# Gate and up products that read their moving columns as two halves woven together

### What does this kernel compute?

```python
D_FF = ((8 * D_MODEL // 3 + 127) // 128) * 128      # 2816, D_MODEL = 1024

def swiglu(h, w_gu, w_down):
    g, u = jnp.split(h @ w_gu, 2, axis=-1)
    return (jax.nn.silu(g) * u) @ w_down
```

### What was edited?

Each chunk number `j` gets a piece size. With size 0 nothing is different. With another size, the columns of the moving operands (the high and the low activations) and of the PSUM output are walked as a piece of the first half, a piece of the second half, the next piece of the first half, and so on. Operands and output have the same order, so each column of the product lands where it did. Chunks 0 and 1 of both halves keep size 0; chunks 2 and 3 have 4, 4 and 5 have 8, 6 and 7 have 16, 8 and 9 have 32, and chunk 10 has 64.

```diff
+            def woven(x, h, j):
+
+                piece = WEAVES[h * FT_HALF + j]
+                return x.rearrange("p (s b e) -> p b s e", s=2, e=piece) if piece else x
+
             def ffn(n, stagger, f=None):
...
                             for k in range(KT):
                                 w = wh[:, which * KT + k, :], wl[:, which * KT + k, :]
-                                ins = exact(B[b][:, :n], *w, hH[:, k, :n], hL[:, k, :n], k == 0, k == KT - 1)
+                                o, xh, xl = (woven(x, h, j) for x in (B[b][:, :n], hH[:, k, :n], hL[:, k, :n]))
+                                ins = exact(o, *w, xh, xl, k == 0, k == KT - 1)
...
+WEAVES = {h * FT_HALF + j: (0, 4, 8, 16, 32, 64)[j // 2] for h in range(2) for j in range(FT_HALF)}
```

### What did one profiled run look like?

The page is one execution under the profiler, slowest core; times in us unless marked ns, Lnnn a source line. Parts: engine busy times, 40 slices in busy tenths (PEclk is TensorE's granted clock), DMA queues, the critical chain, the costliest instruction groups (busy, mean ns, idle before and its releaser), DMA issues.

```text
span 2110.7 us, 32243 instructions
## 1 busy us (share of the span) xinstructions
PE 2023.9 (96%) x13718; PEld 1707.6 (81%) x13718; DVE 1396.9 (66%) x1826; ACT 676.9 (32%) x918; POOL 244.5 (12%) x286
## 2 busy tenths in 40 slices
PE   8999988887999999999999999999999999989998
PEld 7888985554888888886798888889888888868998
DVE  6887553333888599356579668738866874666565
ACT  6554421111421211245532112124211212464343
POOL 1000002321100010400121000031100104001000
PEclk9999999999999999999999999999999999999999
DMA  9646769999656565332136455435645544315674
GB/s 282 213 171 204 249 256 391 412 408 402 202 184 188 154 200 161 109 100 66 41 100 201 139 169 180 127 109 151 197 138 166 180 137 123 120 47 159 182 195 123
DMA packets 384124, 387.19 MB, mean 183 GB/s; under 512 B 18041, under 2 KB 351342, under 8 KB 371566
## 3 DMA queue, kind: packets, MB, share of 16 engines
q1 hardware_dynamic: 355438, 304.31, 44.5%
q0 software_dynamic: 27952, 79.77, 11.4%
q10 hardware_dynamic: 592, 1.05, 0.1%
HBM read 430.68 MB, written 1.05 MB: 205 GB/s over the span
## 4 chain that ended last, share of the span: by engine, by line
PE 79%; DVE 10%; DMA 7%; ACT 2%; issue 1%; POOL 1%; SPq 0%; DVEq 0%; POOLq 0%; ACTq 0%
PE B L2037 23%; PE B L2039 23%; PE B L2038 23%; DMA WB<-in_w 5%; PE B L2497 2%; DVE R L858 2%; PE B L2867 1%; DVE HF L1241 1%; PE B L2532 1%; PE B L2841 1%; DMA W<-in_w 1%; PE B L2852 1%; DVE hL L1229 1%; DVE LO0R L847 1%; DMA W<-in_w,ROWS 0%
## 5 line engine op out<-in xcount | busy, mean ns | idle before, releaser
L2037 PE MATMUL B<-hH,HI 128*128 128x512 f32 x992 | 388.3, 391 | 0.8 <-DVE LO L847 0.8
L2039 PE MATMUL B<-hH,LO 128*128 128x512 f32 x992 | 386.2, 389 | 0.0
L2038 PE MATMUL B<-hL,HI 128*128 128x512 f32 x992 | 386.0, 389 | 0.0
L935 DVE SCALAR_TENSOR_TENSOR MACC<-MADW,CS,MACC 128x1024 f32<-128x1024 f32 x224 | 277.4, 1279 | 7.9 <-DMA MADW<-in_ada_w 2.4
L1596 ACT ACTIVATE HI<-RAW 128x2048 fp32r<-128x2048 f32 (+3 forms) x112 | 181.6, 1621 | 199.7 <-PE B L2039 160.7
L1819 ACT ACTIVATE T<-B 128x512 f32<-128x512 f32 (+1 forms) x88 | 48.0, 545 | 596.3 <-PE B L2039 596.1
L847 DVE TENSOR_TENSOR LO<-RAW,HI 128x2048 fp32r<-128x2048 f32 (+3 forms) x112 | 215.0, 1920 | 16.1 <-ACT HI L1596 12.8
L2037 PEld LDWEIGHTS B<-hH,HI 128*128 128x128 f32 x992 | 186.2, 188 | 39.8 <-DVE LO L847 1.0
L2039 PEld LDWEIGHTS B<-hH,LO 128*128 128x128 f32 x992 | 186.2, 188 | 39.0
L2038 PEld LDWEIGHTS B<-hL,HI 128*128 128x128 f32 x992 | 186.3, 188 | 38.1
L1332 DVE SCALAR_TENSOR_TENSOR XC<-B,MOD,XC 128x256 f32<-128x256 f32 x136 | 60.6, 479 | 195.3 <-PE B L2039 195.1
(11 more groups left out here) (528 smaller groups left out, 4735.5 us busy)
## 6 DMA issues: line engine op xcount, KB each, us to landing
MADW<-in_ada_w POOLq DMA_DIRECT2D x128, 512.0 KB, 3.7
RAW<-in_ffn_w_gu SPq DMA_DIRECT2D x120, 512.0 KB, 5.1
W<-in_w SPq DMA_DIRECT2D x31, 1024.0 KB, 10.8
WB<-in_w SPq DMA_DIRECT2D x28, 1024.0 KB
WA<-in_w SPq DMA_DIRECT2D x17, 1024.0 KB, 10.4
RAW<-in_ffn_w_down SPq DMA_DIRECT2D x36, 384.0 KB, 3.7
RAW<-in_ffn_w_down SPq DMA_DIRECT2D x36, 320.0 KB, 4.2
WAHEAD<-in_w SPq DMA_DIRECT2D x11, 1024.0 KB, 14.7
```

The lines of the kernel that those rows point to most:

```text
L935: ins = V.scalar_tensor_tensor(MACC[:, v, :], MADW[n % 2][:], c, MACC[:, v, :], ALU.mult, ALU.add)
L2037: mm(o, wh, xh, start=first, stop=False, **more)
L2038: mm(o, wh, xl, start=False, stop=False, **more)
L2039: return mm(o, wl, xh, start=False, stop=last, **more)
```

### How fast was the old version?

| what | value |
|---|---|
| median of 2 runs | 2115.51 us (2115.43 to 2115.58) |
| span of the profiled execution | 2110.7 us |
| TensorE matmul busy (PE) | 2023.9 us, 96% |
| TensorE weight load busy (PEld) | 1707.6 us, 81% |
| VectorE busy (DVE) | 1396.9 us, 66% |
| ScalarE busy (ACT) | 676.9 us, 32% |
| mean granted TensorE clock | 0.989 |

### Did it help?

Change in run time: +2.1%.

With the change the kernel took 2158.63 us (2158.62 to 2158.64, two runs), against 2115.51 us before: 43.1 us more. The ratio is 1.0209, with a 95% interval from 1.0179 to 1.0238, so it is slower beyond doubt, by just about 2%.

The account below looks back on a forecast made before the run. The prediction took TensorE streaming as the bound where the change acts: 588 us plus 98 us of woven matmuls, 686 us in all, expected unchanged. With nothing added it forecast 2116 us, 8 in 10 between 2098 and 2195 us.

Parts of the forecast that it names:

- TensorE's stream bounds the woven stretches, so any change of cadence lands on the end in full: Gate and up stretches: TensorE busy all 80 us, other engines ahead; changed cadence in 686 us of woven matmuls reaches the end.
- The pattern is walked at the old cadence, since even the smallest piece is four neighbouring elements: Woven feed-forward matmuls: still 227 ns per 512 columns and 113 ns per 256, so no change, 2116 us.
- The mild variant: Woven matmuls: per 512 columns, pieces of 4 cost 40 ns more (27 us), of 8 13 ns (9 us); 2152 us.
- The rival: Woven operand reads or bank writes: pieces of 4 at half rate add 152 us, 2268 us; slower by over 2%: 0.32.
- the likeliest case: Whole kernel: the weave changes nothing, 2116 us; chance of staying within 2%: 0.65.

### Why was the prediction right on the range and wrong on the mechanism?

**What slowed the kernel.** The 43.1 us come from the order in which TensorE reads its moving columns from SBUF. With the woven reads alone the kernel took 2154.6 us (2113.67 us before, beside it), with the woven output alone 2113.44 us. What is dear in that order is that the 64-byte stretches no longer follow each other modulo 256 bytes: 512 columns took 250, 243, 240 and 237 ns with pieces of 4, 8, 16 and 32 values in place of 227, and 227 again with pieces of 64. A piece of 64 is 256 bytes long, so the next one, 1024 bytes on or back, keeps the round of four stretches. For pieces of 16 and 32 the order is shown to be the cause: with pieces of the same size that jump about as far but keep the round, 512 columns took 227 ns. For pieces of 4 and 8 it is so in part: the same pieces took 229 and 233 ns when one piece of each stretch was read in order, so most of their price goes with the arrangement. But pieces of 8 from every second stretch, out of order, took 233 ns as well. What else sets the prices of these small pieces is open.

**"TensorE's stream bounds the woven stretches, so any change of cadence lands on the end in full" held.** The extra time of the woven matmuls adds up to 43.0 us, and the kernel is 43.1 us slower. No wait, clock or transfer is seen to take part: in an 80 us window TensorE was busy all the time at granted clock 1.00 (2.4 GHz) before and after, and began 363 and then 344 matmuls. The stretch between the two halves of a pass, where nothing is woven, took 82.03 us in both.

**"The pattern is walked at the old cadence, since even the smallest piece is four neighbouring elements" failed.** This was the step of the forecast that went wrong: it put the price of the weave at nothing, and took the length of a piece as what counts. Measured, a stream that takes four neighbouring elements out of every 64 bytes runs at 229 ns, close to the plain 227, though every piece is a jump, while the weave with the same piece size runs at 250. What counts first is where the next 64-byte stretch lies. The Trainium skill's page Advanced Engine Details and Errata, section Memory Cachelines, says that SBUF reads have full performance while accesses stay in the same 16-byte line, and need at least two hits on one; by that rule a piece of four float32 values, with four hits on its line, should be free, and this case's trace does not agree, since the weave of such pieces cost 23 ns in 227.

**The mild variant, a 17th cycle paid at each change of a 64-byte stretch, came near the total by wrong parts.** Plain reading took about 17 cycles for 16 columns (227 ns for 512 at 2.4 GHz), and the variant put the 17th down to the step from one 64-byte stretch to the next. It gave 2152 us, from 40 ns more per 512 columns for pieces of 4, 13 ns for pieces of 8 and nothing for 16 and 32. Measured were 23 and 17 ns, and 13 and 10 ns where it had nothing: 27 us in place of its 36 us for the small pieces, and 16 us more for the larger ones. It could not have priced the larger pieces, because it counts changes of stretch and not their order: pieces of 16 change stretches as often as plain reading does, and cost 13 ns in the weave but nothing in a single stream with a step of 320 bytes.

**The rival, that reads or bank writes go by stretches longer than a small piece, so that pieces of 4 run at half rate (2268 us), was far too dear**: those matmuls took 10% longer, not twice as long. Its other half, the bank writes, cost nothing that shows. The same page of the Trainium skill says that any output pattern in PSUM that isn't contiguous slows matmuls significantly, and also that every two consecutive elements should be contiguous; with an output woven in pieces of 4 to 64, which keeps the latter, the ratio to the kernel before was 0.9999 (0.9990 to 1.0009), so the first of these sentences does not hold here.

**The range, 2098 to 2195 us, held the time; the likeliest case, 2116 us, did not come.** That the range held is in part luck. Its upper end made room for rivals whose prices were wrong, and the errors of the mild variant largely cancelled out in its sum. Slower by over 2% had a chance of a third, for reasons that weren't the one.

### What carries over to other kernels?

A matmul wrote its PSUM output as two halves in turn, in pieces of 4 to 64 float32 values, at no cost that shows. It read its moving operand through several dimensions at full pace too, wherever whole 64-byte stretches were read and each lay one place, 64 bytes, further modulo 256 than the one before. So lay out operands that are to be read by pieces such that a piece is 256 bytes and the jumps are multiples of 256 bytes (pieces 512, 768 or 1024 bytes apart were free), or such that each next 64-byte piece lies 64 bytes further modulo 256 (a step of 320 bytes was free, one of 128, 192 or 256 cost 11 to 15 ns in 227). Where TensorE's stream is the bound, compare the starts of successive matmuls product by product: a change of 4% shows there to the nanosecond, while the share of busy time stays at 96%.

### What did the runs show of the hardware that was not expected?

- The order of the moving reads modulo 256 bytes sets the cadence of float32 matmuls on split operands: with pieces of 16, steps of 5 and 9 stretches cost nothing, 3 and 7 the same 119 ns for 256 columns in place of 113.3. That the memory behind it has four places that are read in turn is what these prices suggest; no run here looked inside. Weight loads ran alongside the matmuls in every run, so whether they have a share in the price is not shown.
- Where it is free, it is free to within 0.4 ns per matmul, with jumps from 320 bytes (single stream, pieces of 16) to over a kilobyte (two streams).
- Where eight matmuls of 16 columns stand ahead of a product of 24, the product's first step took 335 ns in place of 227 and the next nine 231 on average, in the kernel before as in woven chunks with pieces of 64. Averaged over the product this looks like a cadence of 233 ns. What happens in those steps was not tried.
